# A layer's S5 scan carried at every fourth step, with the input loaded by tiles and the output stored in four parts

## The chip, the cores and the metric

One core of a Trainium2 chip. The metric is the device time of one execution in microseconds (us). Engines: TensorE (PE; PEld is its weight load), VectorE (DVE), ScalarE (ACT), GpSimd (POOL), SyncE (SP, which only issues DMAs here).

## What is computed

Two layers of a decoder trunk on 512 tokens of width 1024, all in f32. Of one layer, cut to what matters:

```python
h = rms_norm(x, norm_mix)
qa, ka, va, qkv_b, z_b, beta_b, alpha_b, u_c, gates = split(h @ w_in)
y_a = dilated_attention_mixer(qa, ka, va, ...) @ w_a_out
y_b = gated_deltanet_mixer(...) @ w_b_out
s = gelu(s5_mixer(u_c, ...))             # 256 channels: 16 groups of 16
y_c = (s @ w_c_val) * sigmoid(s @ w_c_gate)
x = x + (g_a * y_a + g_b * y_b + g_c * y_c) @ w_out
x = x + peer_ffn(rms_norm(x, norm_ffn))  # product-key experts
x = x + sigmoid(rms_norm(x, ple_norm) @ ple_w_gate) * (pe @ ple_w)

def s5_mixer(u, ...):                    # for each group: 64 complex states
    state[t] = ab * state[t-1] + bb @ u[t]       # ab, bb complex, from a, dt, b
    y[t] = real(c @ state[t]) + d * u[t]
```

The S5 mixer has 16 x 64 = 1024 complex states, in 8 blocks of 128 partitions; a block has two groups, so it reads and writes 32 of the 256 channels.

## The kernel before

A layer is a chain of phases, each a block of five instruction streams that ends in a barrier of all engines (`clear`): `phase_project`, `phase_attend`, `phase_deltanet`, `phase_tail`. A first small block loads the constants and x (L2194, L2195) and waits for both; a last one stores x (L2235) with one DMA. Inside a phase the order of every engine is written out by hand, and semaphores tie them together: an engine waits for a count, a bank of PSUM is reopened when its reader has counted (`Banks`, `Reader`).

**project** (L312). ScalarE and VectorE norm x by four tiles (`norm_scalar` L266, `norm_vector`, which first waits for the gain), TensorE turns the result into hT (L290), then makes u (`uT`, L349, two products of 512 columns by eight k) and five panels of 256 columns for the attention (L361), each panel followed by transposes of q and k (L371). Meanwhile VectorE works out the S5 parameters from L464 on, places b and c into `bbd` and `s5_out` by 64 copies of 64x16 (L520, L521), and counts `bb_placed`; TensorE turns `bbd` into `s5_in` after its third panel (L381, `S5_AT = 2`). GpSimd builds `rot` (L568 to L582): for each of 8 blocks and 512 steps the unit number e^(i theta t), by doubling, in two passes (`q`) of 4 blocks; each level is six operations, and five more square the factor.

**attend** (L588). 16 heads' slices (`it`, four residues by four slots) and 8 S5 blocks share one schedule. TensorE in iteration it: `scores(it+1)` (L639, L641, L642, into a ring of three banks), `transposed_probs(it-1)` (L650, L653), in even iterations `s5_input(it/2)` (L679), `values(it-2)` (L664), in even ones from 4 on `s5_output((it-4)/2)` (L688, into `ybank`, where four blocks add up), in four of them `beta_alpha` (L696). VectorE: `soft(it)` (L772 to L781: add the distance bias, take the maximum), then in odd iterations from 3 on `recur((it-3)/2)`, the block of the scan, and at 11 and 19 `skip` (L819), which adds d * u. ScalarE: the exponential (L752) and copies out of PSUM.

`recur` turns the input by `rot` so that the recurrence gets a real factor `mag`, scans, and turns back. `turn` is two products of (re, im) with cos and with sin, 2 x 512 elements each:

```python
turn(b, bu[:, b % 2])                                   # L795, twice
ur = turned re * cos + im * sin, im * cos - re * sin    # L803, L804
for part in range(2):
    nc.vector.tensor_tensor_scan(z[:, part, :], over(m.mag[:, b:b + 1], (P, T)), ur[:, part, :], 0.0, ALU.mult, ALU.add)   # L807
turn(b, z[:, :, :])                                     # L795, twice
xs = ...                                                # L813, L814
```

**deltanet** begins with TensorE's L899, on panels that SP loaded in attend. **tail** ends, in its `embedded` parts, with additions to x (L2118) for `UNITS = (0, 1), (2,), (3,)` of the four token tiles; VectorE counts each in `ple_added`.

## Time and profile before

| what | us |
|---|---|
| median of 3 runs (4125.06 to 4128.35) | 4127.82 |
| the profiled execution itself | 4125.72 |
| its span, first to last instruction | 4123.9 |
| busy: TensorE / its weight loads / VectorE / ScalarE / GpSimd | 3736.4 / 2761.5 / 2646.7 / 749.7 / 1887.1 |

The profile is of one execution. Its span lies inside that execution's own time, and a stage's share is read from its own stretch: the busy shares over the whole span mix stages with different limits. L12 is line 12 of the kernel before. A matmul in f32 shows as two instructions, so a product of 128x512 counts x2; a busy time of several is from the first's start to the last's end, and overlaps what follows by the last one's latency.

### The profile page before, as it was taken

The page shows a single profiled execution, that of the slowest core. Times are in us where ns is not written, and L with a number is a line of the kernel's source. Part 1 is how long each engine was busy: PE and PEld are TensorE (multiplying, and loading weights), DVE is VectorE, ACT ScalarE, POOL GpSimd, SP SyncE. Part 2 cuts the span into 40 slices and gives each one's busy share as a digit, 9 for nine tenths or more (in the row PEclk, how much of TensorE's full clock was granted, in tenths as well). Part 3 has the DMA queues.
Part 4 walks back from the last instruction along what each step waited for, and adds up shares of the span by engine and source line. Part 5 has one row for each costly group of instructions (what it writes and reads, how often), then busy time and mean ns, then how long its engine had stood idle before and what let it go on. Part 6 is the DMA issues. An engine that isn't in the chain of part 4 may idle for free. (4 is left out here: it accounts for less than half of the span.)

```text
span 4123.9 us, 42872 instructions
## 1 busy us (share of the span) xinstructions
PE 3736.4 (91%) x15498; PEld 2761.5 (67%) x15498; DVE 2646.7 (64%) x5548; ACT 749.7 (18%) x1387; POOL 1887.1 (46%) x1714
## 2 busy tenths in 40 slices
PE   8889999987899999995798899999878999999947
PEld 7546788876566666652685467888766666666516
DVE  4666214848777677776857662158387777768777
ACT  2244302211100000000222433022110000000002
POOL 6101102777555554566571011027775554555564
PEclk9889999998999999997897899999989999999978
DMA  3301144549999999999623011445499999999996
GB/s 106 113 21 45 52 141 139 143 113 309 408 409 408 409 396 410 403 409 407 239 84 113 31 42 56 141 138 143 111 328 409 409 404 409 404 410 407 404 398 238
DMA packets 331938, 1047.14 MB, mean 254 GB/s; under 512 B 78928, under 2 KB 95952, under 8 KB 312784
## 3 DMA queue, kind: packets, MB, share of 16 engines
q0 software_dynamic: 184320, 537.08, 35.6%
q1 hardware_dynamic: 130352, 488.45, 31.3%
q10 hardware_dynamic: 17056, 18.88, 1.3%
q8 instruction: 124, 2.03, 0.2%
q14 instruction: 86, 0.70, 0.0%
HBM read 1008.49 MB, written 35.78 MB: 253 GB/s over the span
## 5 line engine op out<-in xcount | busy, mean ns | idle before, releaser
L1681 PE MATMUL bank<-v_tile,shared 128*128 128x512 f32 x2048 | 906.4, 597 | 41.3 <-DVE shared L2075 39.0
L2137 POOL DMA_INDIRECT u_rows<-in_peer_u,idx_all x512 | 667.6, 1304 | 525.0 <-DVE act_u L2032 421.8
L2044 DVE SCALAR_TENSOR_TENSOR x<-v_rows,act_w,x 128x1024 f32<-128x1024 f32 x512 | 657.7, 1285 | 354.8 <-DMA v_rows<-in_peer_v,idx_all 313.8
L2137 POOL DMA_INDIRECT v_rows<-in_peer_v,idx_all x512 | 566.6, 1107 | 382.7 <-DVE x L2044 286.0
L2032 DVE CUSTOM_DVE_ANT_0 u_rows<-u_rows,h 128x1024 f32<-128x1024 f32 x512 | 610.4, 1221 | 190.3 <-DMA u_rows<-in_peer_u,idx_all 181.6
L1681 PEld LDWEIGHTS bank<-v_tile,shared 128*128 128x128 f32 x2048 | 391.6, 192 | 494.8 <-issue 444.9
L2147 POOL DMA_INDIRECT first_cells<-first_gate,cell_all x256 | 416.5, 1627 | 590.2 <-DVEq L2024 471.0
L1669 PE MATMUL bank<-hT,bT 128*128 128x256 f32 x2048 | 452.5, 379 | 0.0
L1669 PEld LDWEIGHTS bank<-hT,bT 128*128 128x128 f32 x2048 | 388.4, 190 | 72.0 <-issue 22.0
L1573 PE MATMUL bank<-hT,ring 128*128 128x256 f32 x1536 | 340.6, 383 | 14.3 <-PEq L150 14.2
L1315 POOL TENSOR_TENSOR dn_ct<-dn_lt,mixer_consts 128x512 f32<-128x512 f32 x48 | 64.1, 1336 | 602.9 <-ACT dn_lt L1127 466.5
L1573 PEld LDWEIGHTS bank<-hT,ring 128*128 128x128 f32 x1536 | 293.1, 192 | 56.7 <-issue 16.2
L1669 PE MATMUL bank<-hT,aT 128*128 128x256 f32 x1024 | 236.4, 385 | 32.0 <-DMA aT<-in_peer_ut 17.6
L1876 ACT ACTIVATE shared<-bank 128x512 f32<-128x512 f32 x128 | 76.0, 596 | 961.4 <-PE bank L1681 849.4
L1669 PEld LDWEIGHTS bank<-hT,aT 128*128 128x128 f32 x1024 | 197.3, 194 | 75.3 <-issue 35.2
L1669 PE MATMUL bank<-hT,sT 128*128 128x256 f32 x1024 | 231.5, 379 | 0.0
L1627 PE MATMUL bank<-hT,ring 128*128 128x256 f32 x1024 | 225.9, 379 | 3.5 <-ACT hT L1824 3.5
L1627 PEld LDWEIGHTS bank<-hT,ring 128*128 128x128 f32 x1024 | 194.1, 190 | 34.8 <-issue 7.1
L1669 PEld LDWEIGHTS bank<-hT,sT 128*128 128x128 f32 x1024 | 194.6, 190 | 26.5
L361 PE MATMUL bank<-ring,hT 128*128 128x256 f32 x640 | 151.4, 398 | 0.0
L361 PEld LDWEIGHTS bank<-ring,hT 128*128 128x128 f32 x640 | 150.1, 329 | 1.0 <-issue 0.5
L1601 PE MATMUL bank<-ring,shared 128*128 128x256 f32 x512 | 115.4, 389 | 12.7 <-DVE shared L1932 12.7
(399 smaller groups left out, 4693.7 us busy)
## 6 DMA issues: line engine op xcount, KB each, us to landing
v_tile<-in_peer_v SPq DMA_DIRECT2D x256, 512.0 KB
ring<-in_w_in_panels SPq DMA_DIRECT2D x76, 1024.0 KB
bT<-in_peer_ut SPq DMA_DIRECT2D x128, 512.0 KB
ring<-in_peer_w_query SPq DMA_DIRECT2D x32, 1024.0 KB
aT<-in_peer_ut SPq DMA_DIRECT2D x64, 512.0 KB
sT<-in_peer_ut SPq DMA_DIRECT2D x64, 512.0 KB
first_cells<-zeros SPq DMA_DIRECT2D x16, 1024.0 KB, 12.1
ring<-in_w_abv SPq DMA_DIRECT2D x16, 1024.0 KB
```

The costliest lines, as they stand in the source:

```text
L361: ins = nc.tensor.matmul(bank[:, 0:PANEL], m.hT[:, k, r::4], w[:, k, :], start=(k == 0), stop=(k == KD - 1))
L1315: nc.gpsimd.tensor_tensor(heads(ct[:, i % 2, :]), heads(lt[:, i % NT, :]), over(m.c(f"join{JOINS[i // NT]}").unsqueeze(1), (P, DN, P)), AL ...
L1573: ins = mm(bank[:, cols(mt)], a[:, mt * P:(mt + 1) * P], b[:, cols(half)], start=(n == 0), stop=(n == len(groups) - 1))
L1601: ins = mm(bank[:, cols(t)], comb[:, k, t * P:(t + 1) * P], w[:, k, :], start=(k == 0), stop=(k == KD - 1))
L1627: ins = mm(bank[:, cols(part)], w[:, k, part * P:(part + 1) * P], m.hT[:, k, cols(half)], start=(k == 0), stop=(k == KD - 1))
L1669: ins = mm(pre_bank(p)[:, cols(e % 2)], pre_w[e % DENSE][:, k, :], m.hT[:, k, cols(0)], start=(k == 0), stop=(k == KD - 1))
L1681: ins = mm(acc[t][part][:, :], act_pair[p % AHEAD][:, at:at + P], v_tile[:, e % DENSE, part * 512:part * 512 + 512], start=(e == 0), stop= ...
L1876: f(act_pair[p % AHEAD], pre_bank(p)[:, :], ACT.Gelu_apprx_tanh).then_inc(s.pre_read, 1)
L2032: nc.vector.tensor_tensor_reduce(out=u[:, n % RINGS, :], in0=u[:, n % RINGS, :], in1=h[:, t, :], scale=1.0, scalar=0.0, op0=ALU.mult, op1= ...
L2044: stt(out=m.x[:, 2 + t, :], in0=vr[:, n % RINGS, :], scalar=act_w[:, p % 4, i:i + 1], in1=m.x[:, 2 + t, :], op0=ALU.mult, op1=ALU.add).the ...
L2137: nc.gpsimd.indirect_dma_start(out=rows[:, n % RINGS, :], out_offset=None, in_=table, in_offset=bass.IndirectOffsetOnAxis(ap=idx_all[:, t, ...
L2147: nc.gpsimd.indirect_dma_start(out=cells, out_offset=bass.IndirectOffsetOnAxis(ap=cell_all[:, n:n + 1], axis=0), in_=first_gate[:, 0, n:n ...
```

## The change

**The scan.** With L = 4 (`S5_L`) and C = 128 (`S5_C`), step t = 4c + i. Only the state at every fourth step is carried: X[c+1] = ab^4 X[c] + sum over j of ab^(3-j) bb u[4c+j]. So u is kept by residue (`uT` is written as j, c), `s5_input` is for each part (re, im) the sum of four products of 32 rows and 128 columns in one bank, `recur` works on 128 columns for 512 with `mag` and `rot` for four steps, and `xs` gets a column more, a zero in front, so that its first 128 columns are the states ahead of each group of four. The output at residue i is c ab^(i+1) X[c] plus the near part, the sum over k <= i of (c ab^k bb) u[4c+i-k]: `s5_near`, of which `s5_output` takes four products for each four blocks ahead of its first, then for each block eight products of 32 output rows. `skip` writes `sT` back in order of time.

**Project.** VectorE works out b and c times ab^0 to ab^4 (`powers`) and spreads them by six operations; the buffers are cleared by GpSimd ahead of that (`s5_cleared`). TensorE transposes `spread_b` (16 as before) and makes `s5_near` by 16 products of 32 output rows, which ScalarE copies in four pieces. `rot` has 128 steps and is made in one pass of 8 blocks, from the factor squared twice.

**Load and store.** The first block issues x in four DMAs (tile 0 ahead of the constants) and waits for nothing; `norm_scalar` of layer 0 waits for each tile. In layer 1's tail SP stores tile 2, tiles 0 and 1, and tile 3 in two halves, each when its last addition is counted; the last block is gone.

```diff
-def norm_scalar(m, s, act, step, ss, rms, h):
+def norm_scalar(m, s, act, step, ss, rms, h, first):
+    if first:
+        act.wait_ge(m.once.loaded, 16)
     for t in range(NT):
+        if first:
+            act.wait_ge((m.once.x_landed0, m.once.x_landed1, m.once.x_landed2, m.once.x_landed3)[t], 16)
...
+                    bank = to_act.open()
+                    for half in range(2):
+                        for r in range(4):
+                            for part in range(2):
+                                ins = nc.tensor.matmul(bank[32 * r:32 * r + 32, half * P:(half + 1) * P], spread_b[:, 0, part, 4 * half + r, :],
+                                                       m.s5_out[:, 0:S5_L, part, 4 * half + r, :], start=(part == 0), stop=(part == 1))
...
-            nc.scalar.activation(m.mag[:, :], s5s[:, 4], ACT.Exp).then_inc(s.s5_from_act, 1)
+            step.step(nc.scalar.activation(m.mag[:, :], s5s[:, 4], ACT.Exp, scale=float(S5_L)))
+            nc.scalar.activation(s5s[:, 21], s5s[:, 4], ACT.Exp).then_inc(s.s5_from_act, 1)
...
-                nc.scalar.activation(m.uT[:, mt, :], bank[:, :], ACT.Copy).then_inc(s.act_read, 1)
+                nc.scalar.activation(m.uT[:, mt, :].rearrange("p (j c) -> p j c", j=S5_L), bank[:, :].rearrange("p (c j) -> p j c", j=S5_L),
+                                     ACT.Copy).then_inc(s.act_read, 1)
...
+            for k in range(S5_L):
+                src = powers[:, k].rearrange("p a n (b c) -> p (a n) b c", c=16)
+                step.mark(tt(product[:, 0].rearrange("p (a b c) -> p a b c", a=4, c=16), src, turn_r, ALU.mult))
+                step.step(tt(product[:, 1].rearrange("p (a b c) -> p a b c", a=4, c=16), src, turn_i, ALU.mult))
+                out = powers[:, k + 1].rearrange("p a n c -> p a (n c)")
+                step.mark(tt(out[:, 0], parts_of(0)[:, 0], parts_of(1)[:, 1], ALU.subtract))
+                step.step(tt(out[:, 1], parts_of(0)[:, 1], parts_of(1)[:, 0], ALU.add))
+            v.wait_ge(s.s5_cleared, 1)
...
+            step.mark(nc.gpsimd.memset(spread_b[:, :, :, :, :], 0.0))
+            step.mark(nc.gpsimd.memset(m.s5_out[:, :, :, :, :], 0.0))
+            step.mark(nc.gpsimd.memset(m.s5_near[:, :, :], 0.0))
...
             def s5_input(b):
+                bank = to_act.open()
+                rows = slice(32 * (b % 4), 32 * (b % 4) + 32)
                 for part in range(2):
-                    bank = to_act.open()
-                    nc.tensor.matmul(bank[:, :], m.s5_in[:, part, b * P:(b + 1) * P], m.uT[:, b // 4, :],
-                                     start=True, stop=True).then_inc(s.act_filled, 1)
+                    for j in range(S5_L):
+                        ins = nc.tensor.matmul(bank[:, part * S5_C:(part + 1) * S5_C], m.s5_in[rows, b // 4, part, S5_L - 1 - j, :],
+                                               m.uT[rows, b // 4, j * S5_C:(j + 1) * S5_C], start=(j == 0), stop=(j == S5_L - 1))
+                ins.then_inc(s.act_filled, 1)
...
+                if b % 4 == 0:
+                    for k in range(S5_L):
+                        nc.tensor.matmul(ybank[:, k * S5_C:], m.s5_near[:, b // 4 * S5_L + k, :], m.uT[:, b // 4, 0:(S5_L - k) * S5_C],
+                                         start=(k == 0), stop=False)
+                pe.wait_ge(s.x_ready, b + 1)
+                rows = slice(32 * (b % 4), 32 * (b % 4) + 32)
+                for i in range(S5_L):
+                    for part in range(2):
+                        ins = nc.tensor.matmul(ybank[rows, i * S5_C:(i + 1) * S5_C], m.s5_out[:, i + 1, part, b, :], xs[:, b % 2, part, 0:S5_C],
+                                               start=False, stop=(i == S5_L - 1 and part == 1))
...
-                    nc.vector.tensor_tensor_scan(z[:, part, :], over(m.mag[:, b:b + 1], (P, T)), ur[:, part, :],
+                    nc.vector.tensor_tensor_scan(z[:, part, :], over(m.mag[:, b:b + 1], (P, S5_C)), ur[:, part, :],
...
+                for tiles, d in ((UNITS[1], slice(0, D)), (UNITS[0], slice(0, D)), (UNITS[2], slice(0, D // 2)), (UNITS[2], slice(D // 2, D))):
+                    last = [UNITS.index(tiles), d.stop // PANEL - 1]
+                    sp.wait_ge(s.ple_added, added.index(last) + 1)
+                    some = slice(tiles[0], tiles[-1] + 1)
+                    sp.dma_start(out[:, some, d], m.x[:, some, d]).then_inc(m.once.stored, 16)
+                sp.wait_ge(m.once.stored, 16 * 4)
...
+                sp.dma_start(m.x[:, 0, :], io.x[0, 0:P, :]).then_inc(landed[0], 16)
                 sp.dma_start(consts[:, :], io.consts[:, ALWAYS:]).then_inc(once.loaded, 16)
-                sp.dma_start(m.x[:, :, :], io.x.rearrange("b (t p) d -> p (b t) d", p=P)).then_inc(once.loaded, 16)
-                sp.wait_ge(once.loaded, 32)
+                for t in range(1, NT):
+                    sp.dma_start(m.x[:, t, :], io.x[0, t * P:(t + 1) * P, :]).then_inc(landed[t], 16)
```

How the instructions stand, at three places. TensorE in attend, an even iteration from its `s5_input` on and the next iteration's beginning (scores of L639 to L642 before, L682 to L685 after), before:

```order
L679 MATMUL bank<-uT,s_in 128x512 x2
L664 MATMUL bank<-att_v,att_qk 128x64 x4
L688 MATMUL bank<-s_x,s_out 128x512 x2
L639 MATMUL bank<-work_a 128x512
L641 MATMUL bank<-work_a 128x128
L642 MATMUL bank<-work_a 128x128
```

and after, in the iteration that is block 0's output and block 2's input:

```order
L724 MATMUL bank<-uT,s_in 128x128 x8
L707 MATMUL bank<-att_v,att_qk 128x64 x4
L734 MATMUL bank<-uT,s_near 128x512
L734 MATMUL bank<-uT,s_near 128x384
L734 MATMUL bank<-uT,s_near 128x256
L734 MATMUL bank<-uT,s_near 128x128
L740 MATMUL bank<-s_x,s_out 32x128 x8
L682 MATMUL bank<-work_a 128x512
L684 MATMUL bank<-work_a 128x128
L685 MATMUL bank<-work_a 128x128
```

The places in the order are the same; two products become eight at the input and at the output, and four near products stand ahead of the output of blocks 0 and 4. In other even iterations L734 is absent.

VectorE in attend, one block of the scan and the soft part behind it (the scan is listed under the name SCALAR_TENSOR_TENSOR), before:

```order
L795 TENSOR_TENSOR s_turned<-s_bu,rot 128x1024 x2
L803 TENSOR_TENSOR s_ur<-s_turned 128x512
L804 TENSOR_TENSOR s_ur<-s_turned 128x512
L807 SCALAR_TENSOR_TENSOR s_z<-mag,s_ur 128x512 x2
L795 TENSOR_TENSOR s_turned<-s_z,rot 128x1024 x2
L813 TENSOR_TENSOR s_x<-s_turned 128x512
L814 TENSOR_TENSOR s_x<-s_turned 128x512
L772 SCALAR_TENSOR_TENSOR att_qk<-mixer_consts,bank 128x512
```

and after:

```order
L845 TENSOR_TENSOR s_turned<-s_bu,rot 128x256 x2
L853 TENSOR_TENSOR s_ur<-s_turned 128x128
L854 TENSOR_TENSOR s_ur<-s_turned 128x128
L857 SCALAR_TENSOR_TENSOR s_z<-mag,s_ur 128x128 x2
L845 TENSOR_TENSOR s_turned<-s_z,rot 128x256 x2
L863 TENSOR_TENSOR s_x<-s_turned 128x128
L864 TENSOR_TENSOR s_x<-s_turned 128x128
L822 SCALAR_TENSOR_TENSOR att_qk<-mixer_consts,bank 128x512
```

The same ten operations at a quarter of the columns, in the same place.

TensorE in project, around the third panel of the attention (transposes of q and k, of b, next panel), after:

```order
L367 MATMUL bank<-ring,hT 128x256 x32
L377 MATMUL bank<-consts,att_qk 128x128 x8
L387 MATMUL bank<-consts,s_spread_b 128x128 x16
L393 MATMUL bank<-s_out,s_spread_b 32x128 x16
L367 MATMUL bank<-ring,hT 128x256 x32
```

Of these L393 is new; the 16 transposes stood there before as L381.

## Rows read from the trace of the kernel before

**Rows 1.** table of stages: start:end, length, busy us of each engine (instructions), TensorE clock, DMA

```profile
9.00:116.00 107.00, 99.36 (x430) 90.93 (x431) 55.36 (x151) 28.89 (x52) 77.67 (x187) 1.00 0.27 81
...
125.00:262.00 137.00, 112.48 (x504) 74.95 (x504) 113.04 (x158) 40.22 (x72) 0.49 (x1) 0.80 0.23 85
...
201.00:209.00 8.00, 8.00 (x54) 6.13 (x52) 5.16 (x6) 2.64 (x5) 0.00 (x0) 1.00 0.01 2
```

**Rows 2.** order of time of VectorE in attend: start, us, engine, line, operation [idle before]

```profile
139.97 2.35 DVE L795 TENSOR_TENSOR s_turned<-s_bu,rot 128x1024 f32<-128x1024 f32 x2
...
143.80 2.34 DVE L807 TENSOR_TENSOR_SCAN s_z<-mag,s_ur 128x512 f32<-128x512 f32 x2
...
150.08 0.69 DVE L772 SCALAR_TENSOR_TENSOR att_qk<-mixer_consts,bank 128x512 f32<-128x512 f32 x1 [0.22 <-DVE s_x L814]
...
150.69 0.28 DVE L775 SCALAR_TENSOR_TENSOR att_qk<-mixer_consts,bank 128x128 f32<-128x128 f32 x1
...
152.07 0.15 DVE L831 COPY ba<-bank 128x8 f32<-128x8 f32 x1
...
197.28 0.42 DVE L788 TENSOR_TENSOR att_qk<-bank,small 128x256 f32<-128x256 f32 x1
```

**Rows 3.** order of time of TensorE in attend, after idle

```profile
125.01 2.04 PE L639 MATMUL bank<-work_a 64*128 64x512 f32 x2 [8.55 <-PEq L150]
...
150.82 2.07 PE L639 MATMUL bank<-work_a 64*128 64x512 f32 x2 [3.39 <-DVE att_qk L772]
```

**Rows 4.** order of time of TensorE in attend, dense stretch

```profile
201.68 1.94 PE L688 MATMUL bank<-s_x,s_out 128*128 128x512 f32 x4
...
203.55 1.12 PE L639 MATMUL bank<-work_a 64*128 64x512 f32 x2
...
205.05 0.44 PE L650 MATMUL bank<-consts,att_qk 128*128 128x128 f32 x2
...
206.32 1.00 PE L664 MATMUL bank<-att_v,att_qk 128*128 128x64 f32 x8
```

**Rows 5.** order of time of TensorE, project's first product

```profile
22.08 13.97 PE L349 MATMUL bank<-hT,ring 128*128 128x512 f32 x32 [1.18 <-issue]
```

**Rows 6.** order of time of TensorE, end of attend and beginning of deltanet

```profile
257.74 0.38 PE L672 MATMUL bank<-consts,att_qk 128*128 128x128 f32 x2
...
262.07 9.99 PE L899 MATMUL bank<-hT,ring 128*128 128x512 f32 x16 [3.95 <-PEq L150]
```

**Rows 7.** order of time, end of project, layers 0 and 1: VectorE, then GpSimd

```profile
116.56 0.69 DVE L538 COPY work_a<-bank 128x512 f32<-128x512 f32 x1 [0.52 <-PE bank L371]
...
2170.63 0.69 DVE L538 COPY work_a<-bank 128x512 f32<-128x512 f32 x1 [0.52 <-PE bank L371]
...
60.06 1.26 POOL L573 TENSOR_TENSOR rot<-rot_tmp 128x512 f32<-128x512 f32 x1
...
121.63 2.34 POOL L573 TENSOR_TENSOR rot<-rot_tmp 128x1024 f32<-128x1024 f32 x1
...
124.97 0.53 POOL L727 MEMSET zeros<- 128x512 f32 x1 [1.00 <-POOL rot L573]
...
2176.12 2.34 POOL L573 TENSOR_TENSOR rot<-rot_tmp 128x1024 f32<-128x1024 f32 x1
```

**Rows 8.** DMAs of 0 to 30 us (KB each, us to landing), and VectorE's first operation

```profile
GB/s 0 0 99 170 180 410 426 431 410 426 360 60 0 38 240 246 229 360 415 415 404 404 382 365 158 73 65 92 66 30 5 36 160 186 459 404 197 0 0 0
...
x<-in_x SPq DMA_DIRECT2D x1, 2048.0 KB, 7.8
...
consts<-in_consts SPq DMA_DIRECT2D x1, 128.5 KB, 2.2
...
13.92 0.16 DVE L276 RECIPROCAL small<-small 128x1 f32<-128x1 f32 x1 [13.92 <-DMA gain_mix<-in_norm_mix]
```

**Rows 9.** order of time, the span's end: VectorE and SP

```profile
4115.17 0.42 DVE L2118 TENSOR_TENSOR x<-x,scores 128x256 f32<-128x256 f32 x1
...
4116.60 0.40 SPq L2235 DMA_DIRECT2D out_x<-x  x1
```

More of the change, by code:

```diff
@@ L417, in _ @@
             banks = Reader(act, m.banks[0:3], s.act_filled, s.act_read)
-            norm_scalar(m, s, act, step, ss, rms, h)
+            norm_scalar(m, s, act, step, ss, rms, h, layer == 0)
             norm_copy(m, act, banks, 0)
@@ L440, in _ @@
                 if n == S5_AT:
-                    for part in range(2):
-                        for half in range(2):
+                    for half in range(2):
+                        for part in range(2):
                             bank = banks.take()
-                            nc.scalar.activation(m.s5_in[:, part, half * 512:half * 512 + 512], bank[:, :], ACT.Copy).then_inc(s.act_read, 1)
+                            nc.scalar.activation(m.s5_in[:, half, part, :, :].rearrange("p k n -> p (k n)"), bank[:, :], ACT.Copy).then_inc(s.act_read, 1)
+                    bank = banks.take()
+                    for r in range(4):
+                        rows_ = slice(32 * r, 32 * r + 32)
+                        ins = nc.scalar.activation(m.s5_near[rows_, :, rows_], bank[rows_, 0:2 * P].rearrange("p (k c) -> p k c", c=32), ACT.Copy)
+                        if r < 3:
+                            step.step(ins)
+                    ins.then_inc(s.act_read, 1)
                 if n < 4:
@@ new lines, in _ @@
+            v.wait_ge(s.s5_cleared, 1)
+            for hh in range(2):
+                rows_, cols_ = slice(64 * hh, 64 * hh + 64), slice(16 * hh, 16 * hh + 16)
+                step.mark(nc.vector.tensor_copy(spread_b[rows_, :, :, :, cols_].rearrange("p k a b c -> p (k a) b c"),
+                                                powers[rows_, 0:S5_L, :, 0, :].rearrange("p k a (b c) -> p (k a) b c", c=16)))
+                for part in range(2):
+                    step.mark(ts(m.s5_out[rows_, :, part, :, cols_], powers[rows_, :, part, 1, :].rearrange("p k (b c) -> p k b c", c=16),
+                                 (1.0, -1.0)[part], None, ALU.mult))
@@ new lines, in _, with square @@
+            w = [m.seed[:, 0], m.seed[:, 1]]
+            squared = 0
+            def square(w):
+                e = [pool_w[:, k] for k in range(6)]
+                new = (2, 3) if squared % 2 == 0 else (4, 5)
+                step.mark(tt(e[0], w[0], w[0], ALU.mult))
+                step.step(tt(e[1], w[1], w[1], ALU.mult))
+                step.mark(tt(e[new[0]], e[0], e[1], ALU.subtract))
+                step.step(tt(e[new[1]], w[0], w[1], ALU.mult))
+                step.step(tt(e[new[1]], e[new[1]], e[new[1]], ALU.add))
+                return [e[new[0]], e[new[1]]]
@@ new lines, in _ @@
+            n = 1
+            while n < S5_L:
+                w = square(w)
+                squared += 1
+                n *= 2
+            n = 1
+            while n < S5_C:
+                wr = over(w[0].unsqueeze(2), (P, 8, n))
+                wi = over(w[1].unsqueeze(2), (P, 8, n))
+                re, im = m.rot[:, 0, :, 0:n], m.rot[:, 1, :, 0:n]
+                t = [pool_t[:, k, 0:8 * n].rearrange("p (b n) -> p b n", b=8) for k in range(2)]
+                step.mark(tt(t[0], re, wr, ALU.mult))
+                step.step(tt(t[1], im, wi, ALU.mult))
+                step.step(tt(m.rot[:, 0, :, n:2 * n], t[0], t[1], ALU.subtract))
+                step.mark(tt(t[0], re, wi, ALU.mult))
+                step.step(tt(t[1], im, wr, ALU.mult))
+                step.step(tt(m.rot[:, 1, :, n:2 * n], t[0], t[1], ALU.add))
+                n *= 2
+                if n < S5_C:
+                    w = square(w)
+                    squared += 1
@@ L744, in copy @@
                         act.wait_ge(s.ur_ready, n - 1)
-                    nc.scalar.activation(bu[:, n % 2, 0, :], bank[:, :], ACT.Copy).then_inc(s.act_read, 1)
-                    bank = banks.take()
-                    nc.scalar.activation(bu[:, n % 2, 1, :], bank[:, :], ACT.Copy).then_inc(s.act_read, 1)
+                    nc.scalar.activation(bu[:, n % 2, :, :].rearrange("p a c -> p (a c)"), bank[:, 0:2 * S5_C], ACT.Copy).then_inc(s.act_read, 1)
             for it in range(N + 1):
@@ L794, in turn @@
                 for n in range(2):
-                    step.mark(tt(turned[:, n], src, over(m.rot[:, n, b, :].unsqueeze(1), (P, 2, T)), ALU.mult))
+                    step.mark(tt(turned[:, n], src, over(m.rot[:, n, b, :].unsqueeze(1), (P, 2, S5_C)), ALU.mult))
                 step.settle()
@@ L1795, in _ @@
                     parts[what](*n)
+            if layer == DEPTH - 1:
+                out = io.out.rearrange("b (t p) d -> p (b t) d", p=P)
+                added = [n for what, *n in order if what == "embedding"]
+                for tiles, d in ((UNITS[1], slice(0, D)), (UNITS[0], slice(0, D)), (UNITS[2], slice(0, D // 2)), (UNITS[2], slice(D // 2, D))):
[4 more added lines that the diff above has]
+                sp.wait_ge(m.once.stored, 16 * 4)
         @block.scalar
@@ L2231, in decoder_trunk @@
                 phase_tail(m, layer)
-        with nc.Block() as block:
-            @block.sync
-            def _(sp):
-                sp.dma_start(io.out.rearrange("b (t p) d -> p (b t) d", p=P), m.x[:, :, :]).then_inc(once.stored, 16)
-                sp.wait_ge(once.stored, 16)
 def kernel(**inputs):
```

113 lines of the change are left out of this document (44 added, 69 removed).

## The prediction

> **What bounds the kernel now.** I read the table of stages first, to see which engines work where the change touches. In project (9 to 116 us) TensorE is busy for 99.36 of 107 us. In attend (137 us) VectorE has 113 us of work and TensorE 112, at a mean granted clock of 0.80 [rows 1]. Two engines at 82% that wait for each other in turn: the order of time has to tell which sets the pace.
>
> Then VectorE's order of time in attend [rows 2]. One block of the scan (`recur`) begins at 139.97 and the next head's soft part at 150.08, so a block takes 10.1 us; the soft part of one head takes 2.0 (150.08 to the 128x8 copy at 152.07). A pair of heads carries one block: 10.1 + 2 x 2.0 + about 1 for small things, 15 us. TensorE waits for VectorE's L772 meanwhile: 3.39 us of idle ahead of 150.82 [rows 3]. So VectorE is the bound of attend, by the scan.
>
> Last, TensorE where nothing holds it, at full clock [rows 4]: 1.87 us for a block's s5 output (201.68 to 203.55), 1.50 for a head's scores (203.55 to 205.05), and 1.27 for eleven instructions of 128 columns (205.05 to 206.32: the nine of the turned probabilities, two of an output transpose), 0.115 each. A 512-column instruction takes 0.437 (13.97 us for 32) [rows 5].
>
> **Attend, step by step.** VectorE's block shrinks to a quarter of its columns. The 128x256 operation takes 0.42 us and the 128x128 one 0.28, and the next begins some 0.08 before an end (150.08, 150.69, with 0.69 of busy time) [rows 2]. Two turns of two 128x256 operations are 2 x 0.8, the two pairs of 128x128 ones 2 x 0.5, with 0.4 for the waits behind them. No row shows a scan of 128 columns: the one of 512 takes 1.17 [rows 2], so the new one lies between a 128x128 operation's 0.28 and 1.17; I take 0.4, near a quarter of 1.17 plus a start, and 0.8 for two. The block is then 3.8 us (3.6 to 5.4) instead of 10.1, and a pair of heads on VectorE 3.8 + 4.0 + 1 = 8.8 us.
>
> TensorE keeps its work in another shape. A block's input was 2 products of 512 columns (4 instructions, two for each f32 product) and is now 8 of 128 (16 instructions); its output likewise. At 0.115 each, 16 are 1.84; I take 1.9 with the change of form, where four of 512 are 1.75 and show 1.87. New are the `s5_near` products, once for each four blocks: 512 + 384 + 256 + 128 columns, two instructions each, 5 x 0.437 = 2.2 us. TensorE's sum in attend: scores 16 x 1.50 = 24.0; turned probabilities 16 x 1.04 = 16.6; values, eight short instructions, 16 x 0.9 = 14.4; eight inputs and eight outputs 16 x 1.9 = 30.4; near 4.4; `beta_alpha` 4 x 16 x 0.115 = 7.4; output transposes 0.9. That is **98.1 us**, 12.3 for a pair of heads against VectorE's 8.8 and ScalarE's far less (40 us in all now [rows 1]). The order allows it: soft(it) can begin as soon as scores(it), the first work of iteration it-1 on TensorE, are there, and with the block behind it needs 5.8 us before the output product of iteration it+1 asks for it. **TensorE becomes the bound.** To its sum come 0.9 us of wait at the start (the second score bank waits for the first soft part), 2 us for a beginning at half clock (0 to 5; now the phase begins so, with 2.04 us for L639's two instructions after 8.55 us of idle [rows 3], which shrinks to about 2), and the end, which stays: 4.33 us from the last output transpose at 257.74, over its copy, a table load and the gelus, to deltanet's first product at 262.07 [rows 6]. That is 105.3 us against 137.1 now (125.01 to 262.07): **-31.8**, and the same in layer 1.
>
> A block's output stands between products of 128 rows and L639's of 64, and shows 1.87 us where four times 0.437 are 1.75: about 0.1 us for a change of form [rows 4, 5], which I took. The Trainium skill (TensorEngine Tiling, Key Properties) has a rule that speaks against this part: changing the tiling mode drains the TensorE. By it the sum would carry a whole emptying for each change, which is rival (b); by the trace, 0.1.
>
> **Project.** The phase ends when GpSimd has its table `rot` (121.63 + 2.34), and the next phase begins 1.00 us later; VectorE was done at 117.25 [rows 7]. The new table has a quarter of the columns and is built in one pass of 8 blocks in place of two of 4. Its last level has 512 elements; that level ends at 61.3 in the first of the old passes [rows 7], and two squarings (2.6 us) come on top: near 62, long before TensorE. The three memsets on GpSimd (5632 columns, at 0.53 us for 512 [rows 7] about 6 us) lie ahead of the seed. So project ends with TensorE and VectorE: -6.7, and -7.2 in layer 1, where VectorE is done at 2171.3 and GpSimd at 2178.5 [rows 7]. TensorE pays with 16 products of 32x128 for `s5_near`, 32 instructions of 0.115 = 3.7 us, and some 0.4 of waiting for a bank: +4.1. The four short copies behind them on ScalarE (some 2 us) delay a square whose result TensorE asks for a whole panel of 15 us later: nothing. VectorE's 64 small copies (64 of 0.1 to 0.28 us, 6 to 18) and two memsets give way to 16 operations of 128x512 or 128x256 (0.42 to 0.69 [rows 2], 9 us) and six that spread (about 1 each): about equal, and covered, since VectorE is busy for 55 of project's 107 us [rows 1]; if that cover were gone, its first copies out of PSUM and with them TensorE would be late by a us or two.
>
> **Start.** ScalarE may begin when all of x has landed, 7.8 us after its issue, and VectorE begins at 13.92, held by the gain, which is issued only then [rows 8]. Now SP goes on, and the gain is queued behind x. x is there at 9 as before, and half a megabyte more, at the 410 GB/s and more that the queue reaches [rows 8], makes 10.5: 3.4 us earlier than 13.92, and all up to project's first product at 22.08 [rows 5] moves with it. **-3.4**. Layer 1 has no such part.
>
> **End.** The last addition ends at 4115.59, the store is issued at 4116.60 [rows 9], and the span ends at 4123.9: 7.3 us for 2 MB. Now 256 KB are left; the nearest row is the load of 128.5 KB, landed in 2.2 us [rows 8]. Issue at 4115.8, 2.7 to land, 1 to close: **-4.4** (-3 to -5.5).
>
> **Sum.** Layer 0 up to attend -6.7 + 4.1 - 3.4 = -6.0; attend -31.8; project of layer 1 -7.2 + 4.1 = -3.1; attend -31.8; end -4.4: **-77.1**. The profiled execution, 4125.7 with a span of 4123.9, becomes 4048.6; the median of the runs is 2.1 above it: **4051 us**. Deltanet and tail have nothing changed and begin earlier with the same distances.
>
> **Rivals.**
> (a) *Hand-offs stay on the path.* The two engines answer each other through two or three banks, and a count of one head's chain can miss a wait; short or strided operations may also have a larger fixed part. For it: TensorE waits for L772 in many places now [rows 3]. Against: 3.4 us of slack in each pair. Attend at 115 us, -22 each: 4071.
> (b) *Every change of form drains.* What L639's two instructions show beyond their share is 1.12 - 0.87 = 0.25 us [rows 4, 5]; four new changes a pair at that instead of 0.1 are 5 us a layer: 4061. The 0.1 above speaks against it. It is the rule of the Trainium skill's page TensorEngine Tiling.
> (c) *Slower: the clock.* With 32 rows or 32 columns in use, or with gaps left between short products, the granted clock could stay at 1.2 GHz, as after the idle at 150.82, where L639's two instructions take 2.07 us instead of 1.12 [rows 3, 4]. Half clock throughout makes 196 of the 98.1, attend 201, +64 a layer: 4242. It decides once more than about two fifths of that work runs so (each us then costs one more, and there are 77 to lose). Against: the stretch of 201 to 209, dense with short and 64-row products, has a clock of 1.00 [rows 1].
> (d) *Better.* The clock does not fall at the beginning of attend, nor at deltanet's, where 16 instructions take 9.99 us [rows 6] instead of 16 x 0.437: -5 a layer more: 4041, and 4036 with a faster start.
>
> **Chances.** Forecast (TensorE-bound attend, 4042 to 4060) 0.55; (a) 0.21; (b) 0.08; (d) 0.12; (c) 0.03; and 0.01 that something new takes it all back. The unknown costs (scan, half clock, the ends) are about 10 us either way; with (a), (b) and (d) taken in, the range is **4036 to 4074**. A measurement of this kernel can tell 0.2%, 8 us, from no change: faster 0.96, same 0.01, slower 0.03.
>
> **What would show it.** In the profile after: TensorE near 98% busy in attend and its clock near 1.0; about 105 us from the first score to deltanet's first product; waits of VectorE for scores, and none of TensorE for the scan; a block on VectorE of 3.8 us; GpSimd's table done near 60; project's first product at 18.7; the span's end within 4.5 us of the last addition. Wrong if TensorE still idles for the soft part in each pair (a), if 16 short instructions take over 2.3 us (b), or if the clock in attend is below 0.8 (c).

## The result and the profile after

| | before | after |
|---|---|---|
| median of 4 runs each, us | 4126.44 (4124.64 to 4128.35) | 4100.91 (4096.28 to 4102.26) |
| profiled execution / its span | 4125.72 / 4123.9 | 4101.73 / 4099.8 |
| mean granted TensorE clock in attend, layer 0 | 0.80 | 0.79 |

The ratio is 0.9936 [0.9923, 0.9948]: faster by 25.5 us, where 77 were forecast, and outside the range of 4036 to 4074. The spans of the two profiled executions differ by 24.1 us, and this is where they do:

| term | forecast | measured | read from |
|---|---|---|---|
| start, to project's first product | -3.4 | -2.0 | 22.08 to 20.04 |
| project, layer 0 (first product to attend) | -2.6 | -5.5 | attend begins at 125.01, now 117.49 |
| attend, layer 0 | -31.8 | -7.0 | 137.06 to 130.01 |
| deltanet and tail, layer 0 | 0 | +0.1 | 1814.08 to 1814.16 |
| project, layer 1 | -3.1 | -5.9 | 103.34 to 97.47 |
| attend, layer 1 | -31.8 | -1.0 | 137.39 to 136.38 |
| deltanet and tail, layer 1, to the last addition | 0 | +2.2 | 1798.71 to 1800.87 |
| end, last addition to the span's end | -4.4 | -4.9 | 8.31 to 3.42 |

Everything that was missing is missing in attend. Its table of stages after, one row for each layer, answers to the second of [rows 1] (start:end, length, busy us of TensorE, its weight loads, VectorE, ScalarE, GpSimd with their instructions, TensorE clock, DMA share, GB/s):

```profile
117.49:247.50 130.01, 126.06 (x712) 103.39 (x713) 63.36 (x159) 33.68 (x65) 0.49 (x1) 0.79 0.24 90
2159.13:2295.51 136.38, 132.44 (x713) 108.83 (x713) 63.37 (x159) 33.55 (x65) 0.49 (x1) 0.75 0.23 85
```

VectorE's work is gone as meant (113 to 63 us), and TensorE is now busy for all but 3.95 us of the phase. That rest is the end of the phase, the wait ahead of deltanet's first product, as it was before [rows 6]. Order of time of TensorE, the boundaries of the phases (start, us, engine, line, operation, [idle before]):

```profile
20.04 1.53 PE L355 MATMUL bank<-hT,ring 128*128 128x512 f32 x3 [0.83 <-ACT hT L309]
...
117.49 1.09 PE L682 MATMUL bank<-work_a 64*128 64x512 f32 x2 [2.00 <-PEq L152]
...
247.50 5.46 PE L951 MATMUL bank<-hT,ring 128*128 128x512 f32 x6 [3.94 <-PEq L152]
...
2061.66 0.67 PE L355 MATMUL bank<-hT,ring 128*128 128x512 f32 x1 [0.90 <-ACT hT L309]
...
2159.13 1.09 PE L682 MATMUL bank<-work_a 64*128 64x512 f32 x2 [2.01 <-PEq L152]
...
2295.51 1.19 PE L951 MATMUL bank<-hT,ring 128*128 128x512 f32 x1 [3.94 <-PEq L152]
```

So TensorE waits for nobody in attend, the idle at its beginning has shrunk from 8.55 us [rows 3] to 2.00, and still the phase takes 130 and 136 us. The clock column has the answer (1.00 is 2.4 GHz, 0.50 is 1.2 GHz; a value between them is a stretch with some of each). Table of stages of short stretches in layer 0's attend:

```profile
120.00:124.00 4.00, 4.00 (x27) 3.27 (x27) 3.49 (x8) 2.44 (x5) 0.00 (x0) 0.98 1.01 414
124.00:128.00 4.00, 4.00 (x13) 2.63 (x12) 1.61 (x4) 1.51 (x3) 0.00 (x0) 0.50 0.65 272
128.00:132.00 4.00, 4.00 (x18) 3.44 (x18) 3.65 (x11) 0.60 (x1) 0.00 (x0) 0.50 0.52 191
...
136.00:140.00 4.00, 4.00 (x12) 2.67 (x12) 1.62 (x4) 0.00 (x0) 0.00 (x0) 0.50 1.03 382
...
164.00:184.00 20.00, 20.00 (x149) 17.18 (x147) 13.17 (x33) 6.01 (x12) 0.00 (x0) 1.00 0.00 1
201.00:209.00 8.00, 8.00 (x51) 6.78 (x51) 7.05 (x19) 2.17 (x4) 0.00 (x0) 0.80 0.00 0
```

The phase does not begin at half clock: its first score product takes 1.09 us in both layers, the time at full clock, where it took 2.04 before [rows 3]. In layer 0 the clock falls only at the end of the row from 120 to 124 us, with TensorE busy, and in layer 1 within 3 us of the phase's beginning. From about 124 to 161 us TensorE is busy in every microsecond and has half its clock, 1.2 GHz. From 164 to 184 the same kind of work runs at full clock. The clock falls again later, in the middle of work without a gap: 201 to 209 shows 0.80, where the kernel before had 1.00 in a stretch with the same times [rows 1]. The load of DMA doesn't decide it: the share is 1.03 at a clock of 0.50 from 136 to 140 us, and 0.00 in the row at 0.80. Two places in TensorE's order of time show what that does to one operation, the eight input products of a block, and what stands where the clock comes back:

```profile
130.46 3.78 PE L724 MATMUL bank<-uT,s_in 32*128 32x128 f32 x16
...
156.60 4.58 PE L734 MATMUL bank<-uT,s_near 128*128 128x512 f32 x8
161.12 2.05 PE L740 MATMUL bank<-s_x,s_out 128*32 128x128 f32 x16
163.10 1.12 PE L682 MATMUL bank<-work_a 64*128 64x512 f32 x2
...
169.23 2.05 PE L724 MATMUL bank<-uT,s_in 32*128 32x128 f32 x16
171.21 1.10 PE L707 MATMUL bank<-att_v,att_qk 128*128 128x64 f32 x8
172.24 1.95 PE L740 MATMUL bank<-s_x,s_out 128*32 128x128 f32 x16
174.12 1.12 PE L682 MATMUL bank<-work_a 64*128 64x512 f32 x2
```

At full clock the costing held: an input is 1.98 us from start to next start (1.9 was taken), an output 1.88, scores and the rest as costed. At half clock the input shows 3.78.

**How to read a length with its clock.** Where an engine is never idle, length times mean granted clock is its work in microseconds of full clock. Layer 0: 130.01 x 0.79 = 102.7; layer 1: 136.38 x 0.75 = 102.3. The forecast's sum without its loss at half clock was 103.3. What remains, 27 and 34 us, is time lost to the clock, against the 2 us that the forecast gave it. The kernel before had 0.80 and 0.79 over phases of 137 us, so attend stood at half clock for about 55 and 59 us there, and for 55 and 69 now: the change took the idle out of the phase, and the half clock stayed.

### The profile page after: what moved, and what is told of

Its sections match the earlier page's. It is cut to its first block and busy times, and to the rows that moved or that the text cites. A ratio compares the mean times of both kernels' runs of the same rounds, so it can differ in the third digit from the quotient of the medians.

```text
span 4099.8 us, 43527 instructions
## 1 busy us (share of the span) xinstructions
PE 3766.2 (92%) x15978; PEld 2821.7 (69%) x15978; DVE 2532.3 (62%) x5462; ACT 739.8 (18%) x1381; POOL 1789.6 (44%) x1508
```

## The experiments

Four theories of what keeps the clock down. **A**: the 32 rows that an input product reads (the kernel before read 128, with zeros beside the block's own). **B**: the short products. **C**: the way the phase is entered. **D**: the 32 output rows of the output products. The kernels of e3, e5, e7 and e8 compute what the reference does; those of e1, e2, e4, e6 and e9 keep the kernel's order of work and give other values, as their expectations say.

### e1_rows128: the input over all 128 rows

```diff
-nc.tensor.matmul(bank[...], m.s5_in[rows, b // 4, part, S5_L - 1 - j, :], m.uT[rows, b // 4, ...
+nc.tensor.matmul(bank[...], m.s5_in[:, b // 4, part, S5_L - 1 - j, :], m.uT[:, b // 4, ...
```

> The changed kernel with the block's input products taken over all 128 rows instead of the block's 32 (it adds other blocks' inputs, so the values differ; number, columns and order of instructions are the same). In the changed kernel TensorE is busy without a gap in attend, yet at half clock for about 53 us in layer 0 and 68 in layer 1. Theory A (form): the clock goes by how much of the array the products use, and 32 rows do not lift it. Then half clock falls below 20 us a layer, attend to 105 to 117 us from 130.0 and 136.4, the time to 4055 to 4075. Theory B (shortness: 128-column instructions) and theory C (the way the phase begins: 2 us of idle and then no long product until s5_near at iteration 4): no change, 4095 to 4105.

Measured: 4047.03 us, ratio to before 0.9803 [0.9774, 0.9831]. Nothing but the number of rows differs from the kernel after (and with it the values: e1 mixes the channels of four blocks). Table of stages, attend of layers 0 and 1, and the stretch that had half clock:

```profile
117.35:220.49 103.14, 99.19 (x713) 84.80 (x713) 62.95 (x159) 33.78 (x65) 0.48 (x1) 0.98 0.31 113
2134.05:2243.54 109.49, 105.55 (x713) 89.82 (x713) 63.14 (x159) 33.66 (x65) 0.48 (x1) 0.92 0.28 106
...
128.00:132.00 4.00, 4.00 (x29) 3.33 (x28) 3.53 (x11) 1.30 (x3) 0.00 (x0) 1.00 0.60 219
```

The same 713 instructions take 103 and 109 us for 130 and 136, and from 128 to 132 us there are 29 of them where there were 18. A is borne out as far as this: the rows of the input products decide. Half clock isn't gone with them: layer 1 has 0.92.

### e2_cols128: the output over all 128 output rows

```diff
-nc.tensor.matmul(ybank[rows, ...], m.s5_out[:, i + 1, part, b, :], ...
+nc.tensor.matmul(ybank[:, ...], m.s5_out[:, i + 1, part, 4 * (b // 4):4 * (b // 4) + 4, :].rearrange("p b c -> p (b c)"), ...
```

> The changed kernel with the block's output products over all 128 output rows instead of 32 (other blocks' weights are added in, so the values differ). No output product stands before iteration 4, so under A only the later stretches at half clock (about 15 us in layer 0, 24 in layer 1) can go: attend -5 to -10 us each, 4080 to 4092. Under B or C no change, 4095 to 4105.

Measured: 4098.68 us, ratio 0.9928 [0.9899, 0.9956], no different from the kernel after. Table of stages, attend of layer 0:

```profile
117.49:252.83 135.34, 131.40 (x712) 110.43 (x712) 63.48 (x159) 33.54 (x64) 0.52 (x1) 0.74 0.23 86
```

Layer 1's attend takes 135.5 us. D falls.

### e3_near_early: four full products soon after the phase begins

The near products of blocks 0 to 3 move from ahead of block 0's output to the end of iteration 1; no work is added.

```diff
+                if it == 1:
+                    near(0)
```

> The changed kernel with the first four s5_near products (128 rows, 512 to 128 columns) moved from iteration 4 to the end of iteration 1; nothing added. Theory C: they lift the clock there as they do at iteration 4 (half clock ends within them), and the same mix of products then holds it as it does for 40 us in the changed kernel: attend 110 to 118 us in both layers, 4060 to 4078. Theory A or B: the clock rises for a short time and falls again, since the mix that follows cannot hold it: 4085 to 4102.

Measured: 4100.7 us, ratio 0.993 [0.9899, 0.996]; attend takes 137.71 and 129.73 us. Table of stages of layer 0, around the moved products:

```profile
124.00:128.00 4.00, 4.00 (x16) 3.26 (x16) 0.83 (x1) 1.04 (x2) 0.00 (x0) 0.50 0.89 373
132.00:136.00 4.00, 4.00 (x16) 2.38 (x15) 0.48 (x1) 1.51 (x3) 0.00 (x0) 0.97 1.03 372
136.00:140.00 4.00, 4.00 (x34) 3.65 (x33) 3.75 (x11) 1.54 (x3) 0.00 (x0) 1.00 1.03 380
140.00:144.00 4.00, 4.00 (x30) 3.39 (x29) 2.99 (x8) 1.57 (x4) 0.00 (x0) 1.00 1.03 376
144.00:148.00 4.00, 4.00 (x20) 3.00 (x21) 1.27 (x4) 0.36 (x2) 0.00 (x0) 0.74 1.03 384
```

The clock comes back behind them, earlier than in the kernel after, and falls again between 144 and 148 us with TensorE busy throughout. The two layers' attend together takes 267.4 us, in the kernel after 266.4. C falls as the cause of the loss: what the earlier return gives is lost again further on. What the way in does decide is taken up below, under the table of all variants.

### e4_rows32_long: the input in two long products of 32 rows

```diff
-                    for j in range(S5_L):
-                        ins = nc.tensor.matmul(bank[:, part * S5_C:(part + 1) * S5_C], m.s5_in[rows, b // 4, part, S5_L - 1 - j, :], ...
+                    ins = nc.tensor.matmul(bank[:, :], m.s5_in[rows, b // 4, part, 0, :], m.uT[rows, b // 4, :], start=True, stop=True)
```

> The changed kernel with the block's input as two products of 32 rows and 512 columns in place of eight of 128 columns (the residues' parts are not added up, so the values differ; the columns streamed are the same). Theory B: long instructions lift the clock, attend 105 to 117 us, 4055 to 4075. Theory A: 32 rows still do not, no change, 4095 to 4105. Theory C: no change.

Measured: 4101.87 us (8 runs), ratio 0.9938 [0.9922, 0.9953]; attend 129.60 and 139.18 us, at 0.50 from 124 to 140 us as in the kernel after. B falls: four instructions of 512 columns do what sixteen of 128 did, as long as they read 32 rows, and e1's stay short and have the clock.

### e5_padded: 128 rows, with zeros beside the block's own

Here, unlike in e1, nothing of the computation changes: `u` is kept in a second form, `u_own`, in which each block's 32 rows stand among zeros; two tiles of 128 x 4 x 512 (one of them `bT`'s memory, free in this phase) are cleared by GpSimd, and ScalarE fills them with four short copies for each half of u.

```diff
+                for r in range(4):
+                    rows_ = slice(32 * r, 32 * r + 32)
+                    ins = nc.scalar.activation(by_step(m.u_own[mt][rows_, r, :]), bank[rows_, :].rearrange(...), ACT.Copy)
...
-nc.tensor.matmul(bank[...], m.s5_in[rows, ...], m.uT[rows, b // 4, j * S5_C:(j + 1) * S5_C], ...
+nc.tensor.matmul(bank[...], m.s5_in[:, ...], m.u_own[b // 4][:, b % 4, j * S5_C:(j + 1) * S5_C], ...
```

> The changed kernel with u also kept once for each block, in its own 32 rows with zeros in the other 96 (four more copies on ScalarE for each half of u, and a longer clearing on GpSimd), so that the block's input products take all 128 rows and give the same result. If the rows in the instruction are what the clock goes by, zeros in them or not, it does as the run with 128 rows of real data: attend 103 to 112 us, half clock under 20 us a layer, 4040 to 4056, over 40 us below the changed kernel. If it is the data that counts, the zero rows do not help: 4090 to 4105.

Measured: 4050.45 us (4042.39 to 4053.77, 4 runs) against 4124.93 for the kernel before (13 runs), ratio **0.9819 [0.9803, 0.9835]**. It beats both kernels: -74.5 us, nearly the forecast's 77. That the two are so near is in part luck: project gives 5.7 us more than forecast over the two layers, and in the profiled execution attend of layer 1 takes 111.1 where 105.3 was forecast; that execution is the fastest of the four, 8 us below their median. The added copies cost little: attend begins at 118.18 us for 117.49. Table of stages, attend of both layers, and one input in TensorE's order of time:

```profile
118.18:221.32 103.14, 99.18 (x713) 84.81 (x713) 62.93 (x159) 33.81 (x65) 0.49 (x1) 0.98 0.30 113
2130.15:2241.21 111.06, 107.11 (x712) 91.14 (x713) 63.13 (x159) 33.66 (x65) 0.49 (x1) 0.91 0.28 105
```

```profile
165.60 1.95 PE L733 MATMUL bank<-u_own,s_in 128*128 128x128 f32 x16
167.39 1.00 PE L716 MATMUL bank<-att_v,att_qk 128*128 128x64 f32 x8
```

Three quarters of the rows of `u` hold zeros, and it helps all the same: the rows of the instruction count here, not what is in them. From its start to the next product's, the input of 128 rows takes 1.79 us; that of 32 rows took 1.98 (169.23 to 171.21). Reading fewer rows had saved nothing at full clock, and cost 0.19 us for each input.

### e6_rows64 and e9_rows96: how many rows

```diff
-rows = slice(32 * (b % 4), 32 * (b % 4) + 32)        # for s5_in and uT
+half = slice(64 * (b % 4 // 2), 64 * (b % 4 // 2) + 64)   # e6; e9: 0:96
```

> The changed kernel with the block's input products over 64 rows (its own 32 and a neighbour block's; values differ). Under A (the clock goes by the share of the array in use) it lies between 32 rows (4101) and 128 (4047): half clock 20 to 45 us a layer, 4055 to 4088. Were the bound a matter of 32-row products alone (a mode of their own), 64 rows would already give 4045 to 4052.

> The input products (L724) read 96 rows of the weights and of u, the first three blocks' rows, in place of the block's own 32. The time is that of the kernel after with wider products; for the first three blocks of each half the values are the reference's up to the others' rows, for the fourth they are not. It tells apart two readings of what 128 rows gave (4047 and 4050 us) and what 64 rows did not (4100). By the first, the chip counts what a product occupies, and more rows give more in steps or evenly: 96 rows, three quarters of the array, should then give back most of it or at least a part, 4045 to 4085 us, with attend at 103 to 120 us. By the second, it is the difference of form between the input products and their neighbours of 128 rows, or something that only full height gives: then 96 rows would do no better than 64, 4095 to 4105, with attend at 124 to 139. A value of 4045 to 4055 would say that the step lies between 64 and 96 rows.

Measured: 64 rows 4099.72 us, ratio 0.9936 [0.9916, 0.9956]; 96 rows 4049.97 us, ratio 0.9813 [0.9776, 0.9851]. The first missed both expectations: 64 rows do no better than 32, although that is the height of the score products beside them. The second lies in its first range, a part or most given back, and also in the narrow one that puts the step between 64 and 96 rows. Tables of stages, attend of both layers, for 64 rows and for 96:

```profile
118.76:256.04 137.28, 133.32 (x712) 109.20 (x713) 63.56 (x159) 33.57 (x65) 0.49 (x1) 0.74 0.23 85
2168.13:2292.47 124.34, 120.38 (x712) 99.70 (x713) 63.21 (x159) 33.56 (x65) 0.49 (x1) 0.82 0.25 94
```

```profile
117.72:232.00 114.28, 110.34 (x712) 94.00 (x713) 63.27 (x159) 33.60 (x65) 0.48 (x1) 0.88 0.27 102
2142.47:2256.77 114.30, 110.36 (x712) 93.25 (x713) 63.40 (x159) 33.59 (x65) 0.48 (x1) 0.88 0.27 102
```

All variants together, with length times clock as the work:

| rows of an input product | attend, layers 0 / 1 (us) | clock | work (us) | median |
|---|---|---|---|---|
| 32 (after) | 130.0 / 136.4 | 0.79 / 0.75 | 102.7 / 102.3 | 4100.91 |
| 64 (e6) | 137.3 / 124.3 | 0.74 / 0.82 | 101.6 / 102.0 | 4099.72 |
| 96 (e9) | 114.3 / 114.3 | 0.88 / 0.88 | 100.6 / 100.6 | 4049.97 |
| 128 (e1) | 103.1 / 109.5 | 0.98 / 0.92 | 101.1 / 100.7 | 4047.03 |
| 128, zeros beside (e5) | 103.1 / 111.1 | 0.98 / 0.91 | 101.1 / 101.1 | 4050.45 |

The work is the same within about 2 us in all five; what differs is the clock. The lengths differ between the layers by 6 to 13 us at 32 and 64 rows and by 6 to 8 at 128, as the clock falls and returns at other places of the same work. Whether 96 rows give less than 128 isn't shown: the medians are 4050 and 4047 us, and the profiled execution of e9 was the slower of two that lie 12 us apart.

**Rows occupied, or a change of form?** e9's expectation held that 96 rows would tell these apart. They don't. In order of time, an input of 64 rows and one of 96, each with what follows:

```profile
203.39 2.05 PE L724 MATMUL bank<-uT,s_in 64*128 64x128 f32 x16
205.37 1.10 PE L707 MATMUL bank<-att_v,att_qk 128*128 128x64 f32 x8
```

```profile
146.04 1.95 PE L724 MATMUL bank<-uT,s_in 96*128 96x128 f32 x16
```

The input of 64 rows takes 1.98 us from start to next start, as that of 32 does; the one of 96 takes 1.79, as that of 128 does. So the 0.19 us that the changes of form around an input cost are there at 32 and 64 rows and gone at 96 and 128, which is where the clock divides too. Two readings fit every run here: that the chip counts occupied rows, and that the changes of form keep the clock down. e2 doesn't settle it: it widened only the outputs, and they had paid next to nothing for their form (1.84 to 1.93 us then, 1.86 to 1.88 before it).

**What the rows act on: the return more than the fall.** The clock falls near the beginning of attend with more rows too: in both layers of e9, in layer 0 before the first input product, which starts at 120.77, and in layer 1 of e1 and of e5. What differs is how long it then stays down. Tables of stages, e9 in layer 0 and e1 in layer 1:

```profile
117.72:119.72 2.00, 2.00 (x8) 0.99 (x9) 0.94 (x4) 1.24 (x1) 0.48 (x1) 0.93 0.47 102
119.72:121.72 2.00, 2.00 (x9) 1.78 (x9) 1.97 (x6) 0.77 (x1) 0.00 (x0) 0.50 1.01 422
...
135.72:137.72 2.00, 2.00 (x17) 2.00 (x16) 1.60 (x6) 0.28 (x2) 0.00 (x0) 0.80 1.04 383
```

```profile
2134.05:2136.05 2.00, 2.00 (x5) 0.96 (x7) 0.06 (x1) 1.24 (x1) 0.48 (x1) 0.52 0.41 94
...
2140.05:2142.05 2.00, 2.00 (x13) 1.85 (x12) 0.31 (x1) 0.21 (x1) 0.00 (x0) 0.78 1.02 430
```

The first stretch at half clock lasts some 7 us in layer 1 of e1 and of e5, 17 in both layers of e9, and 37 to 48 in both layers of the kernel after, of e2, of e4 and of e6 (32 or 64 rows). In those last eight cases it ends in the near products (L734), eight instructions of 128 rows and up to 512 columns, or within half a microsecond of them (in the kernel after at 161.4 and 2206.0 us). In e3, where they come early, it ends within them after 14 and 10 us. At 96 and 128 rows the clock is back before any near product has run. e7 agrees: its first stretches last 37 and 34 us, where the kernel before has 14 and 27.

### e7_before_rows32: the rows alone, in the kernel before

```diff
-nc.tensor.matmul(bank[:, :], m.s5_in[:, part, b * P:(b + 1) * P], m.uT[:, b // 4, :],
+nc.tensor.matmul(bank[:, :], m.s5_in[rows, part, b * P:(b + 1) * P], m.uT[rows, b // 4, :],
```

> The kernel before with its s5_input products (128x512, whose weights are zero outside the block's 32 rows) cut to those 32 rows: the same result, the same columns, a fourth of the rows. Under A the kernel before loses what the change lost: half clock in attend from 55 and 59 us up to 75 to 110, time 4133 to 4180. If 32 rows matter only together with short products, or if it is the data that counts, no change: 4124 to 4131.

Measured: 4153.47 us, ratio 1.0066 [1.0046, 1.0086]: cutting away only rows whose weights are zero makes the kernel before slower, by 28.5 us between the medians (19 to 35 by the interval). Table of stages, attend of layer 0:

```profile
127.17:275.01 147.84, 129.55 (x505) 82.49 (x505) 113.79 (x158) 40.42 (x73) 0.48 (x1) 0.72 0.21 79
```

The same instructions take TensorE 129.6 us for 112.5 [rows 1], and the phase 147.8 for 137.1 (layer 1: 147.7 for 137.4). This is the cost of one part of the change, put alone; there it shows although VectorE still has 113 us of work.

### e8_load_store: the load and the store alone, in the kernel before

The parts of the diff on x's four DMAs, `norm_scalar`'s waits and the four stores, and nothing else.

> The kernel before with only the load of x by tiles and the store of the output in four parts. The changed kernel's trace has project's first product 2.0 us earlier and 4.9 us less behind the last addition: 7 us less than the kernel before, 4118 to 4124. If the early end of the span is taken back by something else, 4125 to 4131.

Measured: 4118.72 us (8 runs), ratio 0.9983 [0.9973, 0.9994]: -6.2 us between the medians, -7 by the ratio, as the -2.0 and -4.9 of the table above. In its trace project's first product stands at 20.32 us (22.08 before), and 3.4 us lie behind the last addition (8.3 before).

## Why the prediction was wrong, step by step

**Right: what bounded the kernel, and what bounds it now.** VectorE's scan was the bound; with a quarter of the columns it is not, and TensorE sets the pace without a single wait. In e5 attend takes 103.1 us in layer 0, at a clock of 0.98, and 111.1 in layer 1, at 0.91, where 105.3 was forecast. The costing at 0.115 us for each short instruction and 0.1 for a change of form held. A block on VectorE, order of time in the kernel after, answers to [rows 2]:

```profile
182.78 0.75 DVE L845 TENSOR_TENSOR s_turned<-s_bu,rot 128x256 f32<-128x256 f32 x2
183.56 0.29 DVE L853 TENSOR_TENSOR s_ur<-s_turned 128x128 f32<-128x128 f32 x1
...
184.20 0.74 DVE L857 TENSOR_TENSOR_SCAN s_z<-mag,s_ur 128x128 f32<-128x128 f32 x2
184.97 0.76 DVE L845 TENSOR_TENSOR s_turned<-s_z,rot 128x256 f32<-128x256 f32 x2
...
185.98 0.28 DVE L864 TENSOR_TENSOR s_x<-s_turned 128x128 f32<-128x128 f32 x1
```

3.5 us from 182.78 to 186.26, where 3.8 was forecast; the two scans 0.74 where 0.8 was taken.

**The step that failed: "2 us for a beginning at half clock (0 to 5)".** It measured 27 and 34 us, and none of it was the beginning that the term was named for: attend now begins at full clock, as rival (d) had it. The reasoning took half clock for something that follows idle time and passes, since the rows before showed it behind idle of 8.55 and 3.39 us [rows 3], and took the dense stretch at 1.00 [rows 1] as proof that short and 64-row products don't matter. But that stretch held not one product of 32 rows; the 128 rows of the kernel before's input were not seen as something that the change takes away. The costing counted columns and instructions; rows had no price. In their place the runs show input products of 32 rows that keep the clock down in work without a gap: with 128 rows the same instructions take 103 and 109 us (e1).

**Rival (c) named it, and was put aside.** "With 32 rows or 32 columns in use ... the granted clock could stay at 1.2 GHz": the rows did it (e1, e7), the columns did not (e2). Its size was wrong as well: not throughout, but for 42% and 50% of the phase, twice what the mean clocks of 0.79 and 0.75 lack to 1. That loses 61 us, of which 4 were forecast, and there were 77 to lose; so the kernel ends on neither number, a little faster. That it is faster at all is no merit of the forecast of attend: of the 24.1 us between the two spans, 8.0 come from attend and 18.3 from project, the start and the end, with 2.3 lost in the tail. The prediction's own test, clock in attend below 0.8, is met: 0.79 and 0.75. It deserved far more than 0.03, and the range ought to have reached to its partial form.

**Rivals (a) and (b) fall.** No hand-off stays on the path (idle of 3.95 us in the whole phase, all of it the end). A change of form costs about 0.1 us: an input of 32 rows, with one change ahead of it and one behind, takes 1.98 us from start to next start, one of 128 rows 1.79 (e5). The Trainium skill (TensorEngine Tiling (Array Packing), Key Properties) says that changing the tiling mode drains the engine. By these two numbers a change costs some 0.1 us of time here; whether it has a part in the clock is open.

**A rule that read alone would have misled.** The trace first: 4.00 of 4.00 us busy at a clock of 0.50, four times in a row and more. The Trainium skill (TensorE: Matmul & The Clock Gate, Why this matters for your kernels) tells the reader to keep TensorE busy without gaps in order to reach the full clock. Here it is busy without gaps and does not; the measurement decides. The Trainium skill (TensorE: Matmul & The Clock Gate, Part 3: Packing small matmuls — row/col tiling) says that tiles at different rows or columns run concurrently. A row here looks like it: in project the 32 instructions of L393 change the group of output rows after every four, and follow each other fast (order of time):

```profile
80.48 1.94 PE L387 MATMUL bank<-consts,s_spread_b 128*128 128x128 f32 x16
82.35 1.12 PE L393 MATMUL bank<-s_out,s_spread_b 128*32 128x128 f32 x32
```

**Project: right mechanism, one term mis-sized.** The phase ends with TensorE and VectorE, no longer with GpSimd's table, whose last operation starts at 63.43 us (the forecast said near 62; its own terms, 61.3 and 2.6, add up to 63.9); the border's idle is 2.00 us. The near products were put at 32 x 0.115 = 3.7, plus 0.4. They take 1.05 us from 82.35 to the next panel at 83.40, 0.033 each. L740's sixteen, which all write one group, take 0.117 each. That four groups take turns isn't enough to explain it: the first four of L393, which write one group, start within 0.04 us of each other, and the step to the next group is the longer one, 0.05 to 0.1 us. The reason stays open. So project gained 5.5 and 5.9 us in place of 2.6 and 3.1.

**Start: -2.0 for -3.4.** VectorE still begins with the gain, at 11.58 instead of 13.92 [rows 8]. It was forecast for 10.5: behind x, issued at 3.43 and 8.1 us to land. The queue took longer than half a megabyte at x's rate.

**End: -4.9 for -4.4.** Order of time, SP and VectorE:

```profile
4095.96 0.42 DVE L2179 TENSOR_TENSOR x<-x,scores 128x256 f32<-128x256 f32 x1
4096.41 0.33 SPq L1855 DMA_DIRECT2D out_x<-x  x1
```

3.42 us from the last addition's end to the span's, where 4.5 at most was said.

**Still open.** Why the effect divides between 64 and 96 rows, by occupied rows or by the change of form, and whether the score products of 64 rows take a part in it, was not tried. Something is left at 128 rows too: in e1 the clock falls to 0.50 for 3.4 us from 137.3 and three times in layer 1's attend, each time in or just behind score products or turned probabilities. The 2.2 us more in layer 1's deltanet and tail need no cause in the change: with nothing altered there, the same stretch took 1794.1 us in e9's trace and 1796.0 in e5's.

## What to carry to other kernels

When a matmul is cut down to the rows that hold something (K from 128 to 32), it is no shorter (1.98 us for 1.79 here) and the whole engine's clock may stay down, in all the work beside it: keep the zeros, and treat "fewer rows" as a cost until a trace has shown it. When you forecast that TensorE becomes the bound, write the phase as work divided by clock, and give the clock a range of its own; while another engine set the pace, half clock was in part hidden, and it need not go when the idle goes (55 and 59 us of it before, 55 and 69 after). Read a slow phase by length times mean clock first: if that matches the sum of the work, no wait needs to be looked for.

## What the runs showed of the hardware

- The granted clock falls to 0.50 and stays there for some 38 us with TensorE busy in every one of them, when input products read 32 rows; at 64 the phase shows no better clock (0.74 and 0.82, for 0.79 and 0.75). With 128 rows attend runs at 0.98 in layer 0 and 0.92 in layer 1 (e1), and its first stretch at half clock in layer 1 lasts 7 us for 44.
- Rows of zeros count as rows: 4047.03 us with other blocks' values in them, 4050.45 with zeros, ranges overlapping.
- An input of sixteen instructions takes 1.98 us from start to next start at 32 and at 64 rows, and 1.79 at 96 and at 128.
- Whether the clock goes by the rows that an input occupies or by the changes of form around it, which the 0.19 us between 64 and 96 rows show, no run tells.
- Neither the length of the input products (e4) nor the number of output rows (e2) made a difference to the clock.
- Thirty-two f32 instructions of 128 columns and 32 output rows that change the group of rows after every four follow each other at 0.033 us on average (L393), sixteen that stay in one group at 0.117 (L740); why isn't shown.
